# A hybrid attention, conformer and short-convolution block: conformer projections moved ahead, bias and query rows moved to ScalarE, and splits reordered

### What does this kernel compute?

```python
hn = rmsnorm(h, mix_norm_g)                       # h: 16 meta tokens + 1024 tokens, width 1024
q, k, v, f_logit, conf_a, conf_gate, sc_b, sc_c, sc_u = split(hn @ w_in)   # 512,512,512,8,256,256,256,256,256
c = cumsum(log_sigmoid(f_logit + b_forget))       # 8 heads
s = q @ k.T * 64**-0.5 + c_q[:, None] - c_k[None, :]      # causal mask
attn = softmax(s) @ v                             # 8 heads x 64
glu  = conf_a * sigmoid(conf_gate)
dw   = causal_depthwise_conv31(glu) + b_conf_dw
conf = silu(layernorm(dw)) @ w_conf_pw + b_conf_pw
sc   = sc_b * causal_depthwise_conv3(sc_c * sc_u)
h = h + concat(attn, conf, sc) @ w_out
hn = rmsnorm(h, mlp_norm_g)
h = h + square(relu(hn @ w_mlp1)) @ w_mlp2        # 1024 -> 4096 -> 1024
out = rmsnorm(h, final_norm_g)[:, 16:]            # all float32
```

### What was edited?

Five things are done. (1) Both entries of the second conformer half become numbers 6 and 7 of the stream, ahead of all short convolution entries, and their units come ahead of these in FILL and in TensorE's program. (2) GpSimd splits entries 6, 7, 14, 16 and 17, where it split 6, 9, 14, 16, 17 and 18; VectorE splits 9 and 18 and no longer 7. (3) The padding row is no longer added to the negated sums on VectorE (c_neg is gone): it has rows of its own in kb, copied there by ScalarE, and the signs sit in row_kind; select sums three groups of columns. (4) ScalarE copies lf_t out of PSUM and makes the eight query rows of aug_q. (5) On VectorE and ScalarE several splits and copies of the stream stand behind maxima, keys, weights and the conv taps. The diff leaves out three small hunks (a semaphore's name, the width of row_kind, and the place of the squares beside the first four query entries).

```diff
@@ -66,15 +66,16 @@
 SEL = VALID + NT
 N_PAR = SEL + HEADS
 
-ROW_HI, ROW_LO = 64, 96
+ROW_HI, ROW_PAD, ROW_LO = 64, 80, 96
 N_CONST = 3 * P + HD
 
 
 Q_E = 0
-CONF_E = {(0, 0): 4, (0, 1): 5, (1, 0): 7, (1, 1): 8}
-SC_E = {(0, 0): 6, (0, 1): 9, (0, 2): 11, (1, 0): 16, (1, 1): 17, (1, 2): 18}
+CONF_E = {(0, 0): 4, (0, 1): 5, (1, 0): 6, (1, 1): 7}
+SC_E = {(0, 0): 8, (0, 1): 9, (0, 2): 11, (1, 0): 16, (1, 1): 17, (1, 2): 18}
 K_E = {0: 10, 1: 12, 2: 13, 3: 15}
 PW_E = 14
+AUG_SET = 11
 N_E = 19
 WV = 4
 RAW = 3
@@ -85,7 +86,7 @@
 
 WARM_UP = 11
 TWO_SLOTS = 3
-POOL_RING = (6, 9, 14, 16, 17, 18)
+POOL_RING = (6, 7, 14, 16, 17)
 POOL_LO = (0, 11)
 
 
@@ -116,7 +117,7 @@
 FIRST_E2 = {step: 4 + 2 * i for i, step in enumerate(BIG)}
 
 
-FILL = ["ssq", "q", "bc2", "qt", "conf00", "conf01", "bc0", "sc00", "conf10", "bc1", "conf11", "sc01", "k0c0", "k0c1", "k0c2", "sc02",
+FILL = ["ssq", "q", "bc2", "qt", "conf00", "conf01", "bc0", "conf10", "conf11", "bc1", "sc00", "sc01", "k0c0", "k0c1", "k0c2", "sc02",
         "k1c0", "k1c1", "k1c2", "k2c0", "k2c1", "lnt", "k2c2", "ot0", "lnb", "k3c0", "k3c1", "pw", "k3c2", "ot1", "sc10", "sc11", "sc12"]
 BC = [2, 0, 1]
 FILL_NO = {name: i for i, name in enumerate(FILL)}
@@ -183,8 +184,7 @@
         z = sb("z", [P, 2, P], F32, R_M + KT * P * 4 + 2 * P * 4)
         lf_t = sb("lf_t", [2 * HEADS, TOK], F32, R_P)
         c_t = sb("c_t", [2 * HEADS, TOK], F32)
-        c_neg = sb("c_neg", [2 * HEADS, TOK], F32)
-        pad_row = sb("pad_row", [2 * HEADS, TOK], F32)
+        pad_row = sb("pad_row", [3 * HEADS, TOK], F32)
         assert at[0] <= R_M
         slot2 += [sb("slot2_3", [P, 2, 2 * D], F32R, R_1)] + late_slots
         h = sb("h", [P, D], F32)
@@ -464,7 +464,7 @@
                 load_ring(n)
 
             sp.wait_ge(v_done, NT)
-            for i in range(2):
+            for i in range(3):
                 sp.dma_start(pad_row[HEADS * i:HEADS * (i + 1), :], pad).then_inc(s_pad, 16)
             for n in range(WV + K_E[0] + 1, WV + N_E):
                 load_ring(n)
@@ -500,11 +500,12 @@
             pool.wait_ge(fill_done, FILL_NO["ssq"] + 1)
             nc.gpsimd.memset(kb[HD:P, :].bitcast(F32), 0.0).then_inc(aug_set, 1)
             nc.gpsimd.memset(aug_base[HD:P, :], 0.0).then_inc(aug_set, 1)
-            for i, value in enumerate((0.0, 1.0, -1.0)):
+            for i, value in enumerate((0.0, 1.0, 0.0, -1.0)):
                 nc.gpsimd.memset(row_kind[:, i:i + 1], value).then_inc(aug_set, 1)
-            pool.wait_ge(aug_set, 5)
-            nc.gpsimd.memset(row_kind[0:HEADS, 0:1], 1.0).then_inc(aug_set, 1)
-            nc.gpsimd.memset(row_kind[0:HEADS, 1:3], 0.0).then_inc(aug_set, 1)
+            pool.wait_ge(aug_set, 6)
+            nc.gpsimd.memset(aug_base[ROW_HI:ROW_LO, :], 1.0).then_inc(aug_set, 1)
+            for i, value in enumerate((-1.0, 0.0, 1.0, 0.0)):
+                nc.gpsimd.memset(row_kind[0:HEADS, i:i + 1], value).then_inc(aug_set, 1)
 
             def link(ins):
 
@@ -548,9 +549,9 @@
                 link(nc.gpsimd.tensor_tensor(sc32[:, :], sc32[:, :], sc_s[j][:, 2, SC_K - 1:SC_W], ALU.mult))
 
             steps, split, ring_split = [0], [0], [0]
-            pool.wait_ge(aug_set, 7)
-            split_ring(SC_E[0, 0])
-            split_ring(SC_E[0, 1])
+            pool.wait_ge(aug_set, AUG_SET)
+            split_ring(CONF_E[1, 0])
+            split_ring(CONF_E[1, 1])
 
             pool.wait_ge(s_par, 16)
             pool.wait_ge(glu_done, 2)
@@ -576,7 +577,6 @@
             split_ring(SC_E[1, 0])
             split_ring(SC_E[1, 1])
             split_lo2(0)
-            split_ring(SC_E[1, 2])
             short_product(1)
             short_conv(1)
             for m in POOL_LO[1:]:
@@ -682,12 +683,12 @@
             rms_columns(0)
             stream(7)
             gate_exp(0)
+            stream(8)
             value_hi(7)
+            gate_exp(1)
             rms_columns(1)
-            stream(8)
             stream(9)
             stream(10)
-            gate_exp(1)
             value_hi(8)
 
 
@@ -698,6 +699,18 @@
             act.wait_ge(lf_dve, 3)
             nc.scalar.activation(lf[4][0:TW], lf[3][0:TW], ACT.Ln).then_inc(lf_act, 1)
             stream(11)
+            act.wait_ge(s_pad, 48)
+            act.wait_ge(aug_set, 1)
+            nc.scalar.activation(kb[ROW_HI:ROW_PAD + HEADS, :], pad_row[:, :], ACT.Copy).then_inc(pad_set, 1)
+            act.wait_ge(lft_done, 1)
+            nc.scalar.activation(three_chunks(lf_t[:, :]), ps[0:2 * HEADS, 0:NC3, 0:CH], ACT.Copy).then_inc(lft_evac, 1)
+
+            def query_rows(heads):
+
+                act.wait_ge(aug_step, 7)
+                act.wait_ge(select_set, 1)
+                for hd in heads:
+                    nc.scalar.activation(aug_q[HD:P, hd, :], aug_base[HD:P, :], ACT.Copy, scale=select[HD:P, hd:hd + 1]).then_inc(aug_ready, 1)
 
             def key_hi(p, parts):
 
@@ -718,8 +731,6 @@
                 act.wait_ge(kev_hi, 3 * p + 2 + hd % 2)
                 if hd:
                     act.wait_ge(s_done, hd)
-                else:
-                    act.wait_ge(aug_set, 7)
                 src = k_od[HD:P, :] if hd % 2 else k_ev[0:HD, :]
                 nc.scalar.activation(kb[0:HD, :], src.bitcast(F32), ACT.Copy).then_inc(kb_hi, 1)
 
@@ -762,35 +773,40 @@
                 act.wait_ge(sc_step, SC_STEPS * (j + 1))
                 nc.scalar.activation(mix_hi[:, 6 + j, :], sc32[:, :], ACT.Copy).then_inc(sc_hi, 1)
 
+            key_hi(0, (0,))
             stream(12)
-            key_hi(0, (0,))
             key_hi(0, (1, 2))
             key_again(0)
+            query_rows((0, 1))
             stream(13)
             key_again(1)
             exp(0)
+            query_rows((2,))
             key_hi(1, (0,))
             weights_hi(0)
             exp(1)
             key_hi(1, (1, 2))
             key_again(2)
             weights_hi(1)
+            query_rows((3,))
             stream(14)
             key_again(3)
             exp(2)
+            query_rows((4, 5))
+            key_hi(2, (0,))
+            weights_hi(2)
+            exp(3)
 
             act.wait_ge(ln_step, 3)
             nc.scalar.activation(ln_log[:, :], ln_ve[:, :], ACT.Ln).then_inc(ln_act, 1)
             act.wait_ge(ln_act, 1)
             nc.scalar.activation(ln_rstd[:, :], ln_log[:, :], ACT.Exp, scale=-0.5).then_inc(ln_act, 1)
-            key_hi(2, (0,))
-            weights_hi(2)
-            exp(3)
             normalized(0)
             key_hi(2, (1,))
             key_again(4)
+            mixed_hi(0)
             stream(15)
-            mixed_hi(0)
+            query_rows((6, 7))
             key_hi(2, (2,))
             weights_hi(3)
             short_hi(0)
@@ -835,13 +851,13 @@
             normalized(1)
             key_hi(3, (1,))
             key_again(6)
+            weights_hi(5)
             stream(17)
-            split_hi2(0)
-            weights_hi(5)
             key_hi(3, (2,))
             mixed_hi(1)
+            split_hi2(0)
+            key_again(7)
             stream(18)
-            key_again(7)
             exp(6)
             split_hi2(1)
             exp(7)
@@ -971,32 +987,32 @@
                 nc.vector.scalar_tensor_tensor(values_of(v_sp, t, 1), src, rstd[0:TW, 2 * t:2 * t + 1], values_of(v_sp, t, 0).bitcast(F32),
                                                ALU.mult, ALU.subtract).then_inc(v_evac, 1)
 
+            stream(0)
             add_squares(5, 1)
-            stream(0)
+            stream(1)
             add_squares(6, 1)
             add_squares(7, 1)
-            for e in range(1, 4):
-                stream(e)
+            stream(2)
+            stream(3)
             dve.wait_ge(std_done, 2)
             nc.vector.reciprocal(rstd[0:TW, 0:2 * NT], std[0:TW, 0:2 * NT]).then_inc(rstd_done, 1)
             nc.vector.reciprocal(rstd[:, 2 * NT:2 * NT + 2], std[:, 2 * NT:2 * NT + 2]).then_inc(rstd_done, 1)
             dve.wait_ge(rstd_done, 2)
             nc.vector.tensor_scalar(rstd_q[:, :], rstd[:, 2 * NT:2 * NT + 1], float(HD) ** -0.5, None, ALU.mult).then_inc(rstd_done, 1)
 
-            value_lo(0)
-
             dve.wait_ge(s_const, 16)
             nc.vector.tensor_tensor(diag[0:TW, :, :], ident[0:TW, 0:TW].unsqueeze(1).broadcast_to([TW, NT, TW]),
                                     rstd[0:TW, 0:2 * NT].rearrange("p (t two) -> p t two", two=2)[:, :, 0:1].broadcast_to([TW, NT, TW]),
                                     ALU.mult).then_inc(diag_done, 1)
+            value_lo(0)
             value_lo(1)
             value_lo(2)
             value_lo(3)
             value_lo(4)
             value_lo(5)
 
-            nc.vector.tensor_reduce(select[HD:P, :], ident[HD:P, HD:P].rearrange("p (b a c) -> p c b a", b=2, a=4)[:, :, :, 0:2], AX.XY,
-                                    ALU.add).then_inc(aug_sel, 1)
+            nc.vector.tensor_reduce(select[HD:P, :], ident[HD:P, HD:P].rearrange("p (b a c) -> p c b a", b=2, a=4)[:, :, :, 0:3], AX.XY,
```

(109 more changed lines are left out.)

### Where does the old version spend its time?

How to read it: one execution, slowest core, us unless ns; L and a number is a source line. 1 busy time by engine, 2 the same in 40 slices (tenths; PEclk the granted TensorE clock), 3 DMA queues, 4 the chain that set the end, 5 groups by cost and what they waited for, 6 DMA issues and landing times.

```text
span 302.0 us, 4379 instructions; the slowest of 8 cores (299.1 to 302.0 us)
## 1 busy us (share of the span) xinstructions
PE 276.9 (92%) x1673; PEld 246.3 (82%) x1673; DVE 231.6 (77%) x300; ACT 188.4 (62%) x252; POOL 75.9 (25%) x101
## 2 busy tenths in 40 slices
PE   5999999799999789799799789889999999999991
PEld 5999978799999788798799668767888887777770
DVE  2899961949589999868875476899678778877764
ACT  2599823843331534724846968699875968786933
POOL 0000001011305988888203676000410000000000
PEclk9799999799999999799999999999999999999997
DMA  6999053043036112001163049998999999999911
GB/s 139 302 320 318 23 169 111 0 139 120 21 85 179 31 66 72 2 0 69 30 185 136 2 141 319 329 337 301 305 324 352 335 350 342 353 342 343 347 53 69
DMA packets 11861, 56.33 MB, mean 187 GB/s; under 512 B 1456, under 2 KB 2608, under 8 KB 7232
## 3 DMA queue, kind: packets, MB, share of 16 engines
q1 hardware_dynamic: 11840, 56.05, 56.7%
HBM read 55.52 MB, written 0.52 MB: 186 GB/s over the span
## 4 chain that ended last, share of the span: by engine, by line
PE 33%; DVE 26%; DMA 18%; ACT 10%; issue 5%; POOL 5%; SPq 1%; ACTq 0%; DVEq 0%; POOLq 0%
DMA raw_x<-in_w 9%; PE ps L1361 8%; PE ps L1362 7%; PE ps L1363 7%; DVE slot L1210 5%; DMA x_raw<-in_xt 5%; DMA raw_r<-in_w 4%; POOL slot L519 3%; DVE w_lo L922 3%; ACT slot L824 3%; PE ps L1458 2%; ACT x L627 2%; PE ps L1560 2%; POOL w_lo L526 2%; PE ps L1568 2%
## 5 line engine op out<-in xcount | busy, mean ns | idle before, releaser
L1210 DVE TENSOR_TENSOR slot<-raw_r,slot 128x2048 fp32r<-128x2048 f32 (+1 forms) x23 | 48.0, 2103 | 7.8 <-ACT slot L824 7.7
L824 ACT ACTIVATE slot<-raw_r 128x2048 fp32r<-128x2048 f32 (+1 forms) x23 | 40.3, 1767 | 9.6 <-DMA raw_r<-in_w 9.2
L1361 PE MATMUL ps<-wv_hi,x 128*116 128x256 f32 (+1 forms) x144 | 43.0, 298 | 2.7 <-DVE x L954 2.7
L1362 PE MATMUL ps<-wv_lo,x 128*116 128x256 f32 (+1 forms) x144 | 42.0, 291 | 0.0
L1363 PE MATMUL ps<-wv_hi,x 128*116 128x256 f32 (+1 forms) x144 | 42.0, 291 | 0.0
L1210 DVE TENSOR_TENSOR slot<-raw_x,slot 128x2048 fp32r<-128x2048 f32 x13 | 30.2, 2321 | 7.4 <-ACT slot L824 7.4
L824 ACT ACTIVATE slot<-raw_x 128x2048 fp32r<-128x2048 f32 x15 | 28.7, 1915 | 8.5 <-DMA raw_x<-in_w 8.5
L1361 PE MATMUL ps<-x,w_hi 128*128 128x348 f32 x96 | 31.8, 331 | 1.9 <-DVE w_lo L922 1.0
L594 ACT ACTIVATE w_hi<-raw 128x1024 fp32r<-128x1024 f32 x19 | 20.0, 1059 | 18.4 <-PE ps L1363 12.5
L1362 PE MATMUL ps<-x,w_hi 128*128 128x348 f32 x96 | 30.9, 322 | 0.0
L1363 PE MATMUL ps<-x,w_lo 128*128 128x348 f32 x96 | 30.7, 320 | 0.0
(11 more groups left out here) (210 smaller groups left out, 660.1 us busy)
## 6 DMA issues: line engine op xcount, KB each, us to landing
raw_r<-in_w SPq DMA_DIRECT2D x21, 1024.0 KB, 10.7
raw_x<-in_w SPq DMA_DIRECT2D x15, 1024.0 KB, 10.3
raw<-in_w SPq DMA_DIRECT2D x19, 512.0 KB, 4.0
x_raw<-in_xt SPq DMA_DIRECT2D x8, 290.0 KB, 10.3
x_raw<-in_xt SPq DMA_DIRECT2D x8, 232.0 KB, 8.9
raw<-in_w_v SPq DMA_DIRECT2D x3, 520.0 KB, 8.3
raw<-in_w_v SPq DMA_DIRECT2D x2, 260.0 KB, 4.8
h<-in_x_own SPq DMA_DIRECT2D x1, 512.0 KB, 8.2
```

Of the source, the lines that this page charges most:

```text
L824: nc.scalar.activation(slot2[m % SLOT2][:, 0, c], raw2[raw2_slot(m)][:, c], ACT.Copy).then_inc(hi2_done, 1)
L1210: nc.vector.tensor_tensor(t[:, 1, c], raw2[raw2_slot(m)][:, c], t[:, 0, c].bitcast(F32), ALU.subtract).then_inc(lo2_done, 1)
L1361: nc.tensor.matmul(dst, stat[0], mov[0], start=first, stop=False)
L1362: nc.tensor.matmul(dst, stat[0], mov[1], start=False, stop=False)
```

### How fast was the old version?

| | |
|---|---|
| median of 3 runs (lowest to highest) | 305.07 us (303.66 to 305.42) |
| the profiled execution's own time | 303.78 us |
| its span on the slowest core (all 8 cores) | 302.0 us (299.1 to 302.0) |
| busy: PE / DVE / ACT / POOL | 276.9 / 231.6 / 188.4 / 75.9 us |
| DMA | 56.33 MB, mean 187 GB/s |
| PE waits for VectorE's low part of the attention weights (L1184), 40 to 205 us | 5.5 us in 3 waits |

### What was predicted before the run?

The prediction took the late second weight stream, whose start hangs on VectorE's chain in the attention stage, to bound the kernel. It summed 305.1 - 3 (earlier progress) - 1 (stream's start, net) = 301.1 us, range 298.3 to 304.6.

### Did it help?

Run time went down by 1.5%.

The kernel after the change takes 300.20 us (median of 10 runs, 299.49 to 314.05), the kernel before, on the same chip, 304.87 us: ratio 0.9853, interval [0.9831, 0.9874], so 4.7 us or 1.5% faster. The profiled execution took 299.93 us, with a span of 298.2 us on the slowest core (294.6 to 298.2). On the chip of the first four experiments one die ran at a granted clock of about 0.93 in every run, of the kernel before too, so there the spans of the other die's cores are compared (the median of its four cores, then of the runs, without one run in which this die was at 0.83 too).

The account below looks back on a forecast made before the run.

Parts of the forecast that it names:

- two of the parts: Earlier progress in the attention stage from work taken off VectorE, 3 us, and the second weight stream's start, 1 us net.
- The DMA stream is 0.99 busy late in the kernel, so the end follows its start: Late in the kernel: DMA engines 0.99 busy with the second weight stream; the end follows when that stream gets going.
- VectorE loses 4.9 us of work, worth 3 us: Attention stage: lf_t copy, c_neg and query rows leave VectorE, about 4.9 us, against a 1.2 us split; 3 us earlier progress.
- The late order costs 1 to 2 us on ScalarE and wins the stream's gap, 1 us net: Second stream's start: VectorE splits the last short convolution entry; ScalarE's first large split comes later, costing 1 to 2 us.
- the stream's gap: Second stream at 174 to 181 us: only 146 GB/s against 343 GB/s later, about 4 us of transfers lost, mostly won back.
- The way to a slower kernel: ScalarE's in-order waits hold back keys, exponentials and second stream 2 us more than VectorE saves: 307 us; chance of slower 0.12.

Follow-up runs that it names:

- the first four experiments: Kernel after with one edit each: query rows back on VectorE, entries 4-5 late, conformer order undone, first 60 us undone; spans 298.3, 299.0, 300.8, 299.7 us.

### Why was the prediction right in the time and wrong in its sum?

The main cause: several of VectorE's results reach TensorE sooner between 40 and 180 us, TensorE's 5.5 us of waits for the low part of the attention weights above all, which became none. So TensorE ends its last short convolution unit at 174.7 us in place of 180.4 us. This releases the second stream's entry 4, and the residual transposes start at 191.8 us in place of 197.4 us. Of this lead of 5.6 us 4.7 us are left at TensorE's last matmul (290.6 in place of 295.3 us). The time fell by 4.7 us, to 300.2 us; 301.1 us was forecast, inside 298.3 to 304.6 us. That the number came out owes much to luck: it was summed from two of the parts, and the parts turned out not to add up.

- **"The DMA stream is 0.99 busy late in the kernel, so the end follows its start."** Half of it holds. In the traces with a granted clock of 0.97 or more behind 192 us, TensorE's last matmul ended 7.0 to 8.3 us behind the stream's last landing on every core of one die, whatever was changed. With two of the stream's 1 MB entries issued 4.6 us later and the rest issued as before, the DMA engines idled for 2.0 us more than in a kernel with the query rows on VectorE on the same chip, and the last matmul ended 1.7 us later (the span grew by 0.7 us). What was left out is TensorE's own work as a second bound. It was busy 80.7 of 82 us in 198 to 280 us, before and after, and from the residual transposes to its last matmul it took 97.4 us or more in every trace. The same kernel on a chip that granted a clock of 0.88 there landed its last entry at the same time and ended its matmuls 4.6 us later. From these numbers I estimate that the stream alone sooner would have left the end at about 197.4 + 97.4 = 294.8 us, and TensorE alone sooner at about 287.7 + 7.0 = 294.7 us, against 295.3 us before: the gain needed both, and one unit of TensorE's queue releases both.
- **"VectorE loses 4.9 us of work, worth 3 us."** Near in size: with the forget rows' copy, c_neg and the query rows all back on VectorE the kernel gave back 2.6 us, give or take 2.3 us. How it divides is open. With the query rows alone back TensorE waited 0.4 us for the low part of the weights, yet that kernel's spans were only 2.7 us below those of the kernel before on its chip, where the whole change gives 4.7 to 5.1 us on two others.
- **The conformer order was left out of the sum.** This was the largest omission. With it undone and all else kept, the kernel was as slow as the one before (spans of 300.8 and 301.05 us); done alone, it made the kernel 0.6% slower. GpSimd's 31 taps start 15 us sooner (78.6 in place of 93.9 us), and VectorE's last taps are summed at 130.3 us in place of 137.4 us, so that the maximum of head 3 starts at 131.7 us in place of 139.8 us. But that pays only if VectorE's queue ahead of head 0's weights is emptied as well: with the conformer order alone TensorE still waited 5.7 us for the low part of the weights, with the conformer order alone undone it didn't wait for them at all. Neither half pays by itself: VectorE runs its list strictly in order, and TensorE waits for whichever of its jobs is late. The run that undid the order moved units, stream numbers, a gate and taps together; which of them weighs most is not shown.
- **"The late order costs 1 to 2 us on ScalarE and wins the stream's gap, 1 us net."** Too small, and one term is missing. The whole late order is worth 2.9 us, give or take 2.2 us. With it undone the second stream's entry 2 was issued 1.8 us sooner, as the forecast had it, and the kernel was still slower: a 1.9 us split of a large entry, which TensorE takes up only behind its last short convolution unit, stood ahead of head 5's attention weights on ScalarE, and TensorE waited 2.2 us for these. That unit ended later, and entry 4, which it releases, was issued at 179.9 us in place of 175.0 us. The forecast had no price for the weights coming sooner.
- **The first 60 us were left out too.** The diagonal of rstd, for which TensorE waited 1.8 us in the kernel before, is now made ahead of the first value tile's low part, and the second query entry ahead of the squares; the first conformer unit starts 2.2 us sooner. With these undone the unit started 1.4 us later, and the spans were 1.4 us longer than with only the query rows back on VectorE.
- **The way to a slower kernel** (ScalarE's waits in order holding back keys and the stream) did not come about. ScalarE grew by 4.7 us of busy time (188.4 to 193.1 us), and behind 60 us TensorE's longest wait for it is 0.7 us, for the key rows kb.

The parts are not additive. In the same spans, 1.4 us (first 60 us) and 2.5 us (conformer order), each against the kernel with the query rows on VectorE on the same chip, and by the ratios 2.6 us (bias and rows) and 2.9 us (late order) make 9.4 us, twice the gain. The first two would be larger against the kernel after itself, which did not run on that chip. How these shares rank among themselves remains open, as the last two are known to some 2 us only.

### What carries over to other kernels?

Where several engines with in-order queues feed one busy engine, look for all queues that deliver late to it before judging a part: a move that is worth nothing or less by itself can be what makes another one pay. Put what the busy engine waits for next ahead of bulk work that is only needed later, even when that bulk work gates a stream's next entry. And when a stream and an engine are both 98% busy, don't name one the limit from its share: delay one alone, count how much idle time the delay really gave it, and compare that with how much later the end comes. Here one unit released both, and both had to come sooner.

### What did the runs show of the hardware?

Some operations of GpSimd and VectorE hold each other up for whole instructions. VectorE in the kernel before, then GpSimd in the same time:

```profile
80.74 2.48 DVE L1045 SCALAR_TENSOR_TENSOR dw<-glu,prm,dw 128x128 f32<-128x128 f32 x1
83.15 0.34 DVE L1045 SCALAR_TENSOR_TENSOR sc<-glu,prm,sc 128x128 f32<-128x128 f32 x1
```

```profile
80.66 2.42 POOL L526 TENSOR_TENSOR w_lo<-raw,w_hi 128x1024 fp32r<-128x1024 f32 x1 [11.78 <-ACT w_hi L594]
```

A tap that takes 0.34 us takes 2.48 us when GpSimd's 2.42 us split has begun 0.08 us before it. At the end of the taps the same thing delayed the layer norm in the kernel before: the last add there took 2.35 us beside a split of GpSimd, and 0.29 us in the kernel after (on three of one die's four cores; on the fourth it had taken 0.45 us). Beside GpSimd's short taps VectorE's taps take 0.55 us, and five steps of the forget chain on 116x72 values with two SBUF inputs took 0.44 to 0.54 us in place of 0.23 us. Reductions out of PSUM keep their 0.42 us. The Trainium skill, "SBUF — State Buffer", section "SBUF: two separate sides", states that the port pair that the two share is "an exclusive lock, not a bandwidth split", taken by GpSimd's operations and by VectorE's in a two-port mode or, against a GpSimd operation that reads SBUF, with two SBUF inputs; the trace agrees, with 2.48 us against 0.34 us.

The kernel after still pays for it: its subtraction for the first short convolution row took 3.64 us beside GpSimd's 4.6 us split of the first large entry (0.28 us elsewhere), and TensorE then waited 2.3 us on this core (0.8 us on the die's other three) for the split of the last ring entry, which stands behind it in VectorE's queue.

```profile
167.04 3.64 DVE L1209 TENSOR_TENSOR mix_lo<-sc,mix_hi 128x128 fp32r<-128x128 f32 x1
```
